# Up GEMMs with stationary weights: three products of 256 columns into one sum

**Profile.** The page is one execution under the profiler, slowest core; times in us unless marked ns, Lnnn a source line. Parts: engine busy times, 40 slices in busy tenths (PEclk is TensorE's granted clock), DMA queues, the critical chain, the costliest instruction groups (busy, mean ns, idle before and its releaser), DMA issues.

```text
span 1481.1 us, 19352 instructions
## 1 busy us (share of the span) xinstructions
PE 1451.0 (98%) x7547; PEld 1209.0 (82%) x7547; DVE 1044.1 (70%) x1413; ACT 816.3 (55%) x1163; POOL 65.3 (4%) x100
## 2 busy tenths in 40 slices
PE   6999999999999999999999999899999999999998
PEld 5788887888887787887888888788888888888887
DVE  5656885865556656786775565877888868778886
ACT  3555654444453455654444544586665567766563
POOL 2000000000001000000010000210000012000000
PEclk9999999999999999999999999999999999999999
DMA  8543643566564635543666556336565635356651
GB/s 320 180 153 127 238 170 118 189 228 198 192 206 143 215 118 157 191 138 132 194 230 196 174 186 211 116 114 199 171 198 186 227 127 171 122 175 199 203 184 57
DMA packets 167323, 261.06 MB, mean 176 GB/s; under 512 B 8768, under 2 KB 106720, under 8 KB 166720
## 3 DMA queue, kind: packets, MB, share of 16 engines
q1 hardware_dynamic: 166048, 252.03, 51.8%
q0 software_dynamic: 896, 6.74, 1.2%
q10 hardware_dynamic: 288, 1.05, 0.2%
HBM read 258.74 MB, written 1.05 MB: 175 GB/s over the span
## 4 chain that ended last, share of the span: by engine, by line
PE 83%; DVE 9%; ACT 3%; issue 2%; POOL 1%; DMA 1%; SPq 0%; DVEq 0%; ACTq 0%
PE ps L409 16%; PE ps L480 10%; PE ps L482 10%; PE ps L481 10%; PE ps L410 9%; PE ps L384 7%; PE ps L388 7%; PE ps L386 7%; DVE wlo L1585 3%; PE ps L412 2%; ACT whi L1098 1%; PE ps L534 1%; PE ps L557 1%; DVE x L1604 1%; DVE x L1602 1%
## 5 line engine op out<-in xcount | busy, mean ns | idle before, releaser
L1585 DVE TENSOR_TENSOR wlo<-raw,whi 128x2048 fp32r<-128x2048 f32 (+1 forms) x238 | 528.1, 2229 | 230.3 <-ACT whi L1098 230.3
L1098 ACT ACTIVATE whi<-raw 128x2048 fp32r<-128x2048 f32 (+1 forms) x238 | 441.8, 1866 | 145.0 <-PE ps L482 54.3
L409 PE MATMUL ps<-xT,whi 128*128 128x512 f32 x1008 | 356.4, 395 | 1.6 <-ACT proj L1533 1.6
L410 PE MATMUL ps<-xT,wlo 128*128 128x256 f32 x1152 | 311.1, 280 | 0.0
L480 PE MATMUL ps<-whi,xT 128*128 128x512 f32 (+3 forms) x640 | 251.1, 392 | 8.9 <-DVE xT L1623 3.7
L482 PE MATMUL ps<-whi,xT 128*128 128x512 f32 (+3 forms) x640 | 242.1, 378 | 0.0
L481 PE MATMUL ps<-wlo,xT 128*128 128x512 f32 (+3 forms) x640 | 241.4, 377 | 0.0
L409 PEld LDWEIGHTS ps<-xT,whi 128*128 128x128 f32 x1008 | 189.0, 188 | 44.4 <-ACT proj L1533 2.4
L410 PEld LDWEIGHTS ps<-xT,wlo 128*128 128x128 f32 x1152 | 217.4, 189 | 6.0
L480 PEld LDWEIGHTS ps<-whi,xT 128*128 128x128 f32 x640 | 120.3, 188 | 35.7 <-issue 12.7
L482 PEld LDWEIGHTS ps<-whi,xT 128*128 128x128 f32 x640 | 120.2, 188 | 22.7
(11 more groups left out here) (205 smaller groups left out, 1882.4 us busy)
## 6 DMA issues: line engine op xcount, KB each, us to landing
raw<-in_w_in SPq DMA_DIRECT2D x124, 512.0 KB, 4.7
raw<-in_w_ffn_in SPq DMA_DIRECT2D x88, 512.0 KB, 4.8
raw<-in_w_up SPq DMA_DIRECT2D x88, 512.0 KB, 4.7
raw<-in_w_ffn_out SPq DMA_DIRECT2D x44, 512.0 KB, 4.5
raw<-in_w_down SPq DMA_DIRECT2D x44, 512.0 KB, 4.4
raw<-in_w_branch SPq DMA_DIRECT2D x24, 512.0 KB, 4.8
raw<-in_w_out SPq DMA_DIRECT2D x16, 512.0 KB, 4.4
raw<-in_w_o SPq DMA_DIRECT2D x16, 512.0 KB, 4.5
```

Source lines behind the costliest of these rows:

```text
L409: PE.matmul(ps[:, f, :], hi, m.xT[:, kt], start=kt == 0, stop=False)
L410: mm = PE.matmul(ps[:, f, 0:S], lo, m.xTh[:, kt], start=False, stop=False)
L1098: AC.activation(m.whi[:, i % SPLIT, 0:w], m.raw[:, slot, 0:w], ACT.Copy).then_inc(s.w_hi, 1)
L1585: DV.tensor_tensor(m.wlo[:, i % SPLIT, 0:w], m.raw[:, slot, 0:w], m.whi[:, i % SPLIT, 0:w].bitcast(F32), ALU.subtract).then_inc(s.w_lo, 1)
```

**Starting point.**

| what | before |
| --- | --- |
| time, median of 3 runs | 1482.4 us (1482.22 to 1482.57) |
| time of the profiled execution | 1482.46 us |
| its span in the trace | 1481.1 us |
| granted TensorE clock, mean | 0.999 of full speed |
| TensorE products busy | 1451.0 us (98%), 7547 of them |
| TensorE weight loads busy | 1209.0 us (82%), 7547 of them |
| VectorE busy | 1044.1 us (70%), 1413 instructions |
| ScalarE busy | 816.3 us (55%), 1163 instructions |

**Task.**

```python
# block 1, for each of DEPTH = 2 layers
gu = jnp.einsum('bsd,df->bsf', x, w_ffn_in[l])            # up GEMM, K = 1024
hidden = jax.nn.silu(gu[..., :D_FF]) * gu[..., D_FF:]
ffn = jnp.einsum('bsf,fd->bsd', hidden, w_ffn_out[l])      # down GEMM
x = layer_norm(DN_ALPHA * x + ffn, ln2_g[l], ln2_b[l])
...
# block 2, for each of 2 layers
h = rms_norm_2(x, ffn_norm_g[i]) @ w_up[i]                 # up GEMM, K = 1024
h = depthwise_conv(h, conv_w[i], conv_b[i])                # 3 taps along the sequence
gate, up = jnp.split(h, 2, axis=-1)
x = x + (jax.nn.silu(gate) * up) @ w_down[i]
```

**Modification.**

`by_features` no longer issues one product of 512 columns and one of 256 for a block of weights, but three products of 256 columns, all into the same half of a bank: hi weights by hi tokens, lo weights by hi tokens, hi weights by lo tokens. The copies of second halves on ScalarE (`low_out`) and the sums on VectorE are gone. In block 1 ScalarE applies silu straight from PSUM and VectorE multiplies the other pair straight from PSUM by it; in block 2 VectorE multiplies PSUM by the norm's roots at once. The semaphores up_low, up_read, conv_low and conv_read are gone and the waits of TensorE name the ones that are left.

Beside that, in block 2 the features of the first pair go to banks 2 and 3 and those of the second pair to banks 0 and 1 (`f ^ first` with first = 2), the first pair of step 1 waits only for bank 2 to be free, and two groups of transposes are put two weight tiles later. In the neighbourhood attention of block 1 one split of weights on ScalarE and one normalisation on VectorE change places with their neighbours in the last rounds.

```diff
...
@@ -393,7 +393,7 @@
                         mm.then_inc(s.w_used, 1)
                         n.up("pieces")
 
-    def by_features(name, before):
+    def by_features(name, before, first):
 
         i0 = k.first[name]
         for pair in range(2):
@@ -403,13 +403,11 @@
                 if pair == 0 and j == 0:
                     PE.wait_ge(s.w_lo, i0 + kt // 4 + 1)
                 for f in (2 * pair, 2 * pair + 1):
-                    o = j * 2 * FC + f * P
+                    o, b = j * 2 * FC + f * P, f ^ first
                     hi, lo = [x[:, slot, o:o + P] for x in (m.whi, m.wlo)]
-                    if not end:
-                        PE.matmul(ps[:, f, :], hi, m.xT[:, kt], start=kt == 0, stop=False)
-                    mm = PE.matmul(ps[:, f, 0:S], lo, m.xTh[:, kt], start=False, stop=False)
-                    if end:
-                        mm = PE.matmul(ps[:, f, :], hi, m.xT[:, kt], start=False, stop=True)
+                    PE.matmul(ps[:, b, 0:S], hi, m.xTh[:, kt], start=kt == 0, stop=False)
+                    PE.matmul(ps[:, b, 0:S], lo, m.xTh[:, kt], start=False, stop=False)
+                    mm = PE.matmul(ps[:, b, 0:S], hi, m.xTl[:, kt], start=False, stop=end)
                 if pair == 0 and end:
                     mm.then_inc(s.th0_sum, 1)
                 if pair == 1 and j == 3:
@@ -847,18 +845,18 @@
         h_ready()
         down(0)
         h_turn()
-        reads = 2 * (end - 2) * L
+        reads = (end - 2) * L
         for c in range(2, end):
             def ready(pair, kt):
                 if kt == 0 and c > 2:
-                    PE.wait_ge(s.up_read, reads + 2 * (c - 3) + pair + 1)
+                    PE.wait_ge((s.up_silu, s.up_out)[pair], reads + c - 2)
                 elif kt == 0 and pair:
                     PE.wait_ge(s.h_lo, n["h_lo"] + 1)
 
-            by_features((1, L, "up", c), ready)
+            by_features((1, L, "up", c), ready, 0)
             h_ready()
             down(c - 1)
-        PE.wait_ge(s.up_read, reads + 2 * (end - 2))
+        PE.wait_ge(s.up_out, reads + end - 2)
         up(end, (0,))
         h_ready()
         down(end - 1, (0,))
@@ -1042,15 +1040,16 @@
         def up_features(c):
 
             def ready(pair, kt):
-                if kt == 0 and c == 1:
+                if kt == 0 and c == 1 and pair:
                     PE.wait_ge(s.conv_up, 2 * NSTEP * L + 2)
+                elif kt == 0 and c == 1:
                     bank_free(2)
                 elif kt == 0:
-                    PE.wait_ge(s.conv_read, 2 * (NSTEP - 1) * L + 2 * (c - 2) + pair + 1)
-                if c == 1 and pair == 0 and kt in (2, 4):
-                    (conv_turn, root_turn)[kt // 2 - 1]()
-
-            by_features((2, L, "up", c), ready)
+                    PE.wait_ge(s.conv_up, 2 * NSTEP * L + 2 * c + pair - 1)
+                if c == 1 and pair == 0 and kt in (4, 6):
+                    (conv_turn, root_turn)[kt // 2 - 2]()
+
+            by_features((2, L, "up", c), ready, 2)
 
         def down(c, th, before=None):
             if not th:
@@ -1275,7 +1274,7 @@
                 AC.activation(m.small[:, 6:8], m.small[:, 4:6], ACT.Exp).then_inc(s.lam_exp, 1)
             if g:
                 probs_out(p0, 2 * g - 2, m0 + g - 1)
-            catch(1, L, "na", g, 2, ahead=SPLIT - (g == 4))
+            catch(1, L, "na", g, 2, ahead=SPLIT - (g > 2))
             if g:
                 probs_out(p0, 2 * g - 1, m0 + g - 1)
             catch(1, L, "na", g, 3)
@@ -1376,13 +1375,11 @@
         up_in_half(0, 1)
         split()
         h_hi()
-        def low_out(c, pair):
-            wait_sum((1, L, "up", c), pair)
-            AC.activation(m.prob[:, 2 + pair], ps[:, 2 * pair:2 * pair + 2, S:2 * S], ACT.Copy).then_inc(s.up_low, 1)
-
-        def gate_silu():
-            AC.wait_ge(s.up_read, n.up("up_read", 2) - 1)
-            AC.activation(m.prob[:, 0], m.prob[:, 0], ACT.Silu).then_inc(s.up_silu, 1)
+        def gate_silu(c):
+            wait_sum((1, L, "up", c), 0)
+            if c > 2:
+                AC.wait_ge(s.up_out, n["up_out"])
+            AC.activation(m.prob[:, 0], ps[:, 0:2, 0:S], ACT.Silu).then_inc(s.up_silu, 1)
 
         def features_hi(c):
             AC.wait_ge(s.up_out, n.up("up_out"))
@@ -1395,10 +1392,8 @@
         h_hi(b=2)
         split()
         for c in range(2, NSTEP - 1):
-            low_out(c, 0)
-            gate_silu()
+            gate_silu(c)
             split()
-            low_out(c, 1)
             split()
             features_hi(c)
             split()
@@ -1507,13 +1502,6 @@
                 e = AC.activation(conv[:, f, :], src[:, f, :], ACT.Identity, bias=w[:, 3:4], scale=w[:, 1:2])
             e.then_inc(s.conv_in, 1)
 
-        def low_out(c, pair):
-            wait_sum((2, L, "up", c), pair)
-            if c > 1 or L:
-                AC.wait_ge(s.conv_read, 2 * (NSTEP - 1) * L + 2 * (c - 1) + pair - 1)
-            fs = slice(2 * pair, 2 * pair + 2)
-            AC.activation(lows[:, fs, :], ps[:, fs, S:2 * S], ACT.Copy).then_inc(s.conv_low, 1)
-
         def gate_silu():
             if n["conv"]:
                 AC.wait_ge(s.h_lo, DEPTH * (NSTEP + 1) + n["conv"])
@@ -1540,16 +1528,11 @@
         AC.activation(m.proj[:, 1, 0:S], ps[:, 6, 0:S], ACT.Copy).then_inc(s.conv_root, 1)
         for c in range(1, NSTEP):
             up = (2, L, "up", c)
-            low_out(c, 0)
             hidden_hi(c - 1)
-            if c == NSTEP - 1:
-                low_out(c, 1)
-            else:
+            if c < NSTEP - 1:
                 split_to(k.after[up] - 1 + SPLIT)
             AC.wait_ge(s.conv_up, 2 * NSTEP * L + 2 * c + 1)
             centre(c, feats, 0)
-            if c < NSTEP - 1:
-                low_out(c, 1)
             split_to(k.after[up] - (c == NSTEP - 1) + SPLIT)
             gate_silu()
             AC.wait_ge(s.conv_up, 2 * NSTEP * L + 2 * c + 2)
@@ -1857,13 +1840,15 @@
         qk_out(P, 0)
         catch(1, L, "na", 0, 0, ahead=SPLIT - 1)
         for g in range(5):
-            if g:
+            if g in (1, 2, 3):
                 normalise_pair(h0, g - 1)
             if g < 4:
                 biased_maxima(h0, p0, g)
             if g < 3:
                 qk_out(P, (g + 1) % 2)
             catch(1, L, "na", g, 1, ahead=0 if g else SPLIT)
+            if g == 3:
+                normalise_pair(h0, g)
             if g == 1:
                 DV.wait_ge(s.lam_exp, L + 1)
                 then(DV.scalar_tensor_tensor(out=m.small[:, 8:9], in0=m.small[:, 6:7], scalar=-1.0, in1=m.small[:, 7:8],
@@ -1988,17 +1973,12 @@
         hidden_half(1)
         split(2)
         h_lo()
-        def features_out(c, pair):
-            wait_sum((1, L, "up", c), pair)
-            DV.wait_ge(s.up_low, n.up("up_low"))
-            if pair and c > 2:
+        def features_gated(c):
+            wait_sum((1, L, "up", c), 1)
+            DV.wait_ge(s.up_silu, n.up("up_silu"))
+            if c > 2:
                 DV.wait_ge(s.h_lo, n["h_hi"])
-            DV.tensor_tensor(m.prob[:, pair], ps[:, 2 * pair:2 * pair + 2, 0:S], m.prob[:, 2 + pair], ALU.add).then_inc(s.up_read, 1)
-
-        def features_gated():
-            DV.wait_ge(s.up_silu, n.up("up_silu"))
-            DV.wait_ge(s.up_read, 2 * n["up_silu"])
-            DV.tensor_tensor(m.prob[:, 1], m.prob[:, 1], m.prob[:, 0], ALU.mult).then_inc(s.up_out, 1)
+            DV.tensor_tensor(m.prob[:, 1], ps[:, 2:4, 0:S], m.prob[:, 0], ALU.mult).then_inc(s.up_out, 1)
 
         def features_lo(c):
             hb = slice(c % 2 * 2, c % 2 * 2 + 2)
@@ -2011,10 +1991,8 @@
         h_lo(b=2)
         split()
         for c in range(2, NSTEP - 1):
-            features_out(c, 0)
             split()
-            features_out(c, 1)
-            features_gated()
+            features_gated(c)
             split()
             features_lo(c)
             split()
@@ -2182,11 +2160,8 @@
         def features_out(c, pair):
             wait_sum((2, L, "up", c), pair)
             fs = slice(2 * pair, 2 * pair + 2)
-            DV.wait_ge(s.conv_low, n.up("conv_low"))
-            DV.tensor_tensor(feats[:, fs, :], ps[:, fs, 0:S], lows[:, fs, :], ALU.add).then_inc(s.conv_read, 1)
-            DV.wait_ge(s.conv_read, n.up("conv_read"))
             DV.wait_ge(s.conv_root, L + 1)
-            DV.tensor_tensor(feats[:, fs, :], feats[:, fs, :], roots, ALU.mult).then_inc(s.conv_up, 1)
+            DV.tensor_tensor(feats[:, fs, :], ps[:, 2 - 2 * pair:4 - 2 * pair, 0:S], roots, ALU.mult).then_inc(s.conv_up, 1)
 
         def hidden():
             DV.wait_ge(s.conv_silu, n.up("conv"))
```

More of the change, by code:

```diff
@@ L64 @@
     "latent_out", "k_out",
-    "up_in", "up_low", "up_read", "up_silu", "up_out", "hidden", "h_turned", "h_hi", "h_lo", "x_sum",
-    "tables", "vv_squared", "sg_in", "sg_mixed", "o_turned", "o_hi", "o_lo", "conv_w", "conv_up", "conv_in", "conv_sum", "conv_silu", "conv_out", "conv_low", "conv_read", "conv_root",
```

(2 more changed lines are left out.)

**Estimate beforehand.** The prediction took TensorE to bound the kernel where the change acts. From 1482.4 us it added 12 us for third products and subtracted 2 us for the edges: 1492.4 us, range 1487 to 1497 us.

**Effect.** The edit hardly moved the run time (+0.4%).

The kernel became slower: 1488.28 us (1487.87 to 1488.53) against 1482.37 us (1482.11 to 1482.57), a ratio of 1.004 with a 95% interval of 1.0027 to 1.0052. That is 5.9 us more where 10.0 us were forecast.

A forecast was written before the change was run, and what follows sets the result against it.

The forecast's parts named there:

- TensorE sets the end in the up GEMMs: Up GEMMs: ScalarE and VectorE end ahead of TensorE, so dropping 72 copies and as many sums gives almost nothing.
- A block of weights costs 0.360 us instead of about 0.350 us: Up GEMMs: a third product's fixed cost adds 0.008 to 0.013 us in each of 1152 blocks, taken as 12 us.
- The rival that products cost by their columns alone: Up GEMMs: block stays at 0.347 us, only edges remain, about 1480 us; no own chance, within 0.2% had 0.05.
- The edges: Bank order in the conv FFN, attention orders and stage ends: together they give back 2 us.
- The half microsecond: Attention's new orders and the shorter way to hidden features at stage ends: may give another half microsecond together.
- The turned banks in block 2: Conv FFN: the first pair starts in banks already free, taking away most of 1.6 us of waiting.

**Why the prediction was right, and one of its terms too small.**

**TensorE sets the end in the up GEMMs, so that work taken from the other engines gives nothing there: right.** The change took 46 us of work from VectorE and 38 us from ScalarE, and the up steps still became longer, 11.20 to 11.52 us each. In the two timelines TensorE never stands idle inside an ordinary up step, before or after. With a block put back to two products and the direct reading of PSUM kept, a step took 11.20 us, as before the change: the direct reading made it no shorter.

**A block of weights costs 0.360 us instead of about 0.350 us, and that is the main cause: right, and shown.** The kernel with everything of the change but the third product, where a block is again one product of 512 columns and one of 256 (the half of the bank with hi·lo is then left unread), took 1476.6 us, against 1488.28 us with three products: 11.7 us, for 1152 products more and the same columns. The prediction had put this term at 12 us. The traces give it as 0.32 us for each step of 32 blocks, about 11.4 us in 36 steps. Three rivals fell with measured numbers: the new waits (1476.6 us with all of them kept), sums into the same columns of PSUM (with the third product sent to the other half of the bank in seven of eight blocks, 1486.68 us and still 0.36 us a block), and changes of weights (with both products of the hi weights next to each other, 1488.15 us and still 11.51 us a step). The last two are single runs, and their steps in the trace are what decides. Every product here has a weight load of its own, so how much of the fixed cost belongs to the product and how much to its load stays open.

The bounds of this term came from two short stretches, 0.347 and 0.352 us a block. Over a whole step the block took 0.350 us, in the middle; against 0.360 us a whole step would have given 1152 x 0.010 = 11.5 us with hardly a range.

**The rival that products cost by their columns alone: wrong.** It would have kept the block at 0.347 us and the kernel at about 1480 us; the block went to 0.360 us. The Trainium skill's page "TensorE: Matmul & The Clock Gate", section "Back-to-back issue gap", gives 2.5 ns beside the columns for a product by itself at the full clock, and says too that in a stream of weight loads and products both set the spacing. An estimate by the first figure alone makes the third product cost 1152 x 2.5 ns = 2.9 us. By the measurement that figure does not hold for this stream, in which each product has its own weight load: it is 13 to 14 ns above the columns here, and the measurement decides.

**The edges (the waits and orders outside the up steps' own products) give back 2 us: the step that was mis-sized.** They gave back 5.3 us by the two traces, and with the third product taken out again the rest of the change made the kernel 5.6 us faster. That is why the kernel lost 5.9 us and not 10. The half microsecond that the prediction allowed for the new orders in the attention and the ends of the stages together is the part that was wrong: by the traces they gave 2.4 + 0.9 = 3.3 us. The terms:

- The new orders in the neighbourhood attention are worth 2.2 us by the times and 2.4 us by the traces: with both undone the kernel took 1490.45 us against 1488.28 us, and with only ScalarE's part undone 1490.27 us. Before the change TensorE waited 2.5 us in all for a copy of transposed probabilities that stood behind two splits of weights on ScalarE, 3.7 us of work. The wait stood in the trace of before, and the prediction gave it no price of its own; it named only waits in the up GEMMs, though the diff changed an order in the attention.
- The turned banks in block 2 had been counted at most of a wait of 1.6 us. With them undone, and the two groups of transposes back in their old places, the kernel took 1489.99 us, 1.7 us more; by the traces it is 2.1 us. This part was about right.
- The ends of block 2's FFNs gained 0.9 us by the traces. The wait for the last lo part of the hidden features (0.2 us in the trace of before) is gone. The gain stands also in the trace of the kernel with two products put back, so it does not come from the third product. That the shorter way from PSUM to the hidden features brings it is argued and not shown.

A wait can cost more than its idle time. The wait at the first up GEMM of block 2 shows 0.78 us of idle time in the trace of before, counted from the end of the product ahead of it, and it cost 1.04 us:

```profile
1030.09 0.39 PE L388 MATMUL ps<-whi,xT 128*128 128x512 f32 x1
1031.25 0.50 PE L409 MATMUL ps<-xT,whi 128*128 128x512 f32 x1 [0.78 <-ACT proj L1533]
1031.59 0.28 PE L410 MATMUL ps<-xT,wlo 128*128 128x256 f32 x1
```

The starts lie 1.16 and 0.34 us apart, where products of 512 columns without a wait start 0.23 us apart: 0.93 + 0.11 us lost. Products in a row overlap by 0.16 us there (0.39 us long, started every 0.23 us), and a wait ends that overlap too.

The size of the whole thus came out 4 us too high with the direction and the cause right: 11.4 us lost to the third product, 5.3 us given back by three edges, of which the attention's was the one that the prediction missed most of.

**What to carry to other kernels.**

Where TensorE is full, count products as well as columns. Splitting a wide product so that the sum is formed in PSUM cost 10 ns for each product more here, and the copies and additions that it saves on other engines are worth something only where one of them ends the step. Take the price of a block from a whole step in the trace, from its first product to the next GEMM's first. And read the list of TensorE's waits for every line near a hunk of the diff: here two small reorderings gave back 4.4 of the 11.4 us that the large part cost. To price such a wait, take the distance between the starts of the products on either side of it, not the idle time alone.

**What the runs showed of the hardware.**

The spacing of the GEMMs' products is their columns and a fixed part of 13 to 14 ns, at 256, 288 and 512 columns. In the timeline of the kernel before, products of 288 columns:

```profile
95.32 0.29 PE L480 MATMUL ps<-whi,xT 128*128 128x288 f32 x1
...
97.98 0.29 PE L482 MATMUL ps<-whi,xT 128*128 128x288 f32 x1
```

Twenty spacings lie between, 2.66 / 20 = 0.133 us each, where 288 columns at 2.4 GHz (granted clock 0.999) are 0.120 us. Twenty-four products of 512 columns lie between the start of a down GEMM and that of the next up step:

```profile
360.07 0.62 PE L384 MATMUL ps<-whi,aTh 128*128 128x512 f32 x2
...
365.53 0.39 PE L409 MATMUL ps<-xT,whi 128*128 128x512 f32 x1
```

They take 5.46 / 24 = 0.2275 us each, against 0.2133 us for the columns. At 256 columns, where the changed kernel takes 11.52 us for the 96 products of an up step, it is 0.120 against 0.1067 us.

The rule does not reach down to this kernel's transposes, which are products of 128 columns with an identity matrix:

```profile
1032.77 1.03 PE L1027 MATMUL ps<-ident,proj 128*128 128x128 f32 x8
1033.56 0.47 PE L409 MATMUL ps<-xT,whi 128*128 128x512 f32 x1
```

Eight of them take 0.79 us until the next product starts, 0.099 us each, where 128 columns are 0.053 us. Whether that comes from the width or from the kind of product was not tried, so the price above is shown for no split into products narrower than 256 columns.

The fixed part was not quite the same when widths alternate. By the spacings above one product of 512 columns and one of 256 should take 0.2275 + 0.120 = 0.3475 us, and a whole step shows 0.350 us. So the third product cost 0.010 us and not the 0.013 us that the fixed part alone would give. Why the alternation costs 0.0025 us stays open.
